# Encoder layer with product-key experts on one core: two of five dense tiles keep their sum in PSUM over all rounds, and the first U products do not wait for the last store of gates

## The chip, the cores and the metric

The kernel runs on one core of one Trainium2 chip. The metric is the device time of one execution in microseconds (us), the median of three timed runs. One more execution was recorded by the hardware profiler; every row below is from that one.

## What is computed

One encoder layer on two batches with the same weights: a prompt of 256 positions and a sample of 1024, of width 1024. First a token mixing (differential attention beside a Fourier mixing), then PEER, a retrieval over 128 x 128 experts of one neuron each, with a LayerNorm behind either. The change touches PEER only:

```
def chunk(xc):
    q = (xc @ wq).reshape(TOKEN_BLOCK, PEER_HEADS, 2, PEER_HALF)
    sc = jnp.einsum('thcd,hcnd->thcn', q.astype(jnp.float32), subkeys.astype(jnp.float32))
    s_top, i_top = lax.top_k(sc, PEER_TOPK)
    ...
    best, pos = lax.top_k(cand, PEER_TOPK)
    eidx = jnp.take_along_axis(cidx, pos, axis=-1)
    g = jax.nn.softmax(best, axis=-1)
    act = jax.nn.gelu(jnp.einsum('td,thkd->thk', xc, u[eidx]).astype(jnp.float32))
    coef = (g * act).astype(xc.dtype)
    return jnp.einsum('thk,thkd->td', coef, v[eidx])
```

So each token has 8 heads x 16 = 128 experts of 16384, and the sum of their V rows, weighted by gate times GELU, is added to x.

## The kernel before

The ten tiles of 128 tokens are treated in two ways. Five tiles (two of the prompt, three of the sample, `NG`) are *gathered*: GpSimd fetches the U row and then the V row of each of the 128 slots by indirect DMA into a ring of row buffers, and VectorE makes one dot product (line 1786) or one multiply-add (line 1797) of 128x1024 per slot. The other five (`ND`) are *dense*: for every expert of the 16384 the product with U is computed, multiplied by a gate that is zero for nearly all tokens, and multiplied by V. The gates are spread to a table in DRAM before (`spread_gates`), one store of 4 MB per half tile.

**The mixed rounds.** 32 rounds run dense and gathered work beside each other. A round `q` takes four columns of 128 experts (`e` = 0 to 3; `c = 4q + e`). TensorE computes four *products* of U with the 640 dense tokens (`activations`, line 1335, 48 matmuls each, into `act_psum[e % 2]`, which is `twin[0]` for even and `twin[1]` for odd `e`) and then the *sums* with V (`sums`, line 1346): for each dense tile `t` and each `e` one *part* of six matmuls of 512 columns. Both operands are split in a high and a low half, so there are three terms. U comes in by SP's queue (`load_u`, line 535), ScalarE rounds its high half (`u_hi`), VectorE takes the low one (`u_lo`, line 1577); V likewise (lines 545, 1583). ScalarE applies the GELU (`gelu`), VectorE multiplies by the gates (`gated_part`, line 1820), ScalarE rounds the result (`gated_hi`), VectorE takes the rest (`lo_part`, line 1825). At the end of a round VectorE adds the five sums from PSUM to x in SBUF (`add`, line 1832, 128x1024 each).

PSUM holds four buffers of 128x1024 (`twin[0]` to `twin[3]`), and tile `t` sums into `acc[t]`. In the kernel before every tile starts anew in every round; tiles 0 to 3 use the four buffers and tile 4 uses `twin[2]` again.

VectorE's list of a round is written by hand in `DVE_ORDER`: `1` is one item of the gathered work (a slot, or a piece of a top-k search called look), `g`, `l`, `u`, `v` are the steps above for the expert of that number, `a0` to `a3` are adds, `*` is what items are left, and `p` at the head is the last add of the round before. The five gathered groups' halves begin at the rounds in `HALF_AT` (0, 6, 12, ...): U rows of a group in one half, V rows in the next. The searches of two tiles (`HELD`) run in these rounds too; their scores wait in DRAM (`held_scores`) and are fetched by `load_held` on SP's queue, which runs in order.

**How the stage starts.** `started` is raised by VectorE once x is transposed and split. `g_out[0]` and `g_out[1]` count the stores of gates from the two halves of `spread`; `spread[1]` lies where `ah`, `al` and the x of the gathered group (`xcur`, in `peer_sb`) will be, `spread[0]` where `uh[0]` will be. ScalarE waits for all three before its first `u_hi`, and copies x to `xcur` (`load_x`) behind it; VectorE's rounds wait for that copy (`x_cur`).

## Time and profile before

| | |
|---|---|
| three timed runs | 3517.49, 3519.7, 3522.6 us, median 3519.7 |
| the profiled execution | 3513.76 us, its span 3512.0 us |
| TensorE (PE) busy | 3006.5 us, 86% of the span |
| VectorE (DVE) busy | 3026.5 us, 86% |
| ScalarE (ACT) busy | 952.8 us, 27% |
| GpSimd (POOL) busy | 1951.7 us, 56% |
| DMA | 956.86 MB, mean 272 GB/s |
| mixed rounds on TensorE | from 1658.47 us of the span to the 3470s |
| the adds of line 1832 | 160, 191.6 us in all, 1214 ns each |

The busy shares are averages over stages of different kind. The mixed rounds take the second half of the span, and it is the waits in them that tell what the change can move. A busy time of TensorE is modelled at its end, so a matmul that begins before the one ahead of it is shown as finished is nothing unusual.

### The profile page before, as it was taken

The page shows a single profiled execution, that of the slowest core. Times are in us where ns is not written, and L with a number is a line of the kernel's source. Part 1 is how long each engine was busy: PE and PEld are TensorE (multiplying, and loading weights), DVE is VectorE, ACT ScalarE, POOL GpSimd, SP SyncE. Part 2 cuts the span into 40 slices and gives each one's busy share as a digit, 9 for nine tenths or more (in the row PEclk, how much of TensorE's full clock was granted, in tenths as well). Part 3 has the DMA queues.
Part 4 walks back from the last instruction along what each step waited for, and adds up shares of the span by engine and source line. Part 5 has one row for each costly group of instructions (what it writes and reads, how often), then busy time and mean ns, then how long its engine had stood idle before and what let it go on. Part 6 is the DMA issues. An engine that isn't in the chain of part 4 may idle for free.

```text
span 3512.0 us, 44656 instructions
## 1 busy us (share of the span) xinstructions
PE 3006.5 (86%) x15310; PEld 2402.0 (68%) x15310; DVE 3026.5 (86%) x5625; ACT 952.8 (27%) x1604; POOL 1951.7 (56%) x1628
## 2 busy tenths in 40 slices
PE   8899994877995017876999999999999999999995
PEld 5454442554484016665998888888989899998985
DVE  5359789998998998884999899989898999989999
ACT  1310011563011008775213121212222122222211
POOL 0005777433566618894444554557666667666662
PEclk9799997999997559998999999999999999999998
DMA  8108999546999704558887888889999899999995
GB/s 272 46 31 291 376 399 394 165 132 231 315 351 401 310 0 96 121 121 235 288 290 274 323 282 300 276 297 348 339 333 351 318 351 343 344 341 334 355 322 201
DMA packets 449500, 956.86 MB, mean 272 GB/s; under 512 B 193648, under 2 KB 220400, under 8 KB 448752
## 3 DMA queue, kind: packets, MB, share of 16 engines
q0 software_dynamic: 184320, 671.17, 52.9%
q1 hardware_dynamic: 264944, 282.56, 24.1%
q8 instruction: 146, 2.39, 0.3%
q14 instruction: 90, 0.74, 0.1%
HBM read 902.24 MB, written 51.38 MB: 272 GB/s over the span
## 4 chain that ended last, share of the span: by engine, by line
PE 40%; DVE 8%; DMA 4%; issue 3%; ACT 0%; POOL 0%; SPq 0%; DVEq 0%; POOLq 0%; ACTq 0%
PE twin L1335 20%; PE twin L1346 19%; DVE peer_sb L1797 2%; DVE xln L1797 1%; DMA spread_gates<-big 1%; DVE vl_sb L1583 1%; DVE ul_sb L1577 1%; DMA spread_gates<-wbuf 1%; DMA xln<-in_pv,idx_sb 1%; DVE gate_sb L1820 1%; DVE xln L1832 1%; DMA peer_sb<-in_pv,idx_sb 1%; PE twin L1304 0%; DVE al_sb L1825 0%; DMA look_sb<-held_scores 0%
## 5 line engine op out<-in xcount | busy, mean ns | idle before, releaser
L1335 PE MATMUL twin<-xh_sb,uh_sb 128*128 128x320 f32 x2048 | 471.9, 312 | 52.0 <-DVE ul_sb L1577 43.8
L1335 PE MATMUL twin<-xl_sb,uh_sb 128*128 128x320 f32 x2048 | 469.5, 311 | 0.0
L1335 PE MATMUL twin<-xh_sb,ul_sb 128*128 128x320 f32 x2048 | 468.9, 310 | 0.0
L709 POOL DMA_INDIRECT late_sb<-in_pv,idx_sb x212 | 306.3, 1445 | 181.2 <-DVE xln L1797 65.1
L1346 PE MATMUL twin<-vh_sb,ah_sb 128*128 128x512 f32 x1280 | 395.8, 391 | 7.1 <-issue 6.7
L1346 PE MATMUL twin<-vl_sb,ah_sb 128*128 128x512 f32 x1280 | 394.9, 390 | 0.0
L1346 PE MATMUL twin<-vh_sb,al_sb 128*128 128x512 f32 x1280 | 394.6, 390 | 0.0
L709 POOL DMA_INDIRECT late_sb<-in_pu,idx_sb x210 | 293.9, 1400 | 170.5 <-DVE big L1786 111.5
L1335 PEld LDWEIGHTS twin<-xh_sb,uh_sb 128*128 128x128 f32 x2048 | 344.9, 189 | 60.0 <-issue 58.1
L1335 PEld LDWEIGHTS twin<-xl_sb,uh_sb 128*128 128x128 f32 x2048 | 344.5, 189 | 0.0
L1335 PEld LDWEIGHTS twin<-xh_sb,ul_sb 128*128 128x128 f32 x2048 | 344.1, 189 | 0.0
L683 POOL TENSOR_SCALAR big<-small,big 128x128 f32<-128x128 f32 x288 | 258.0, 906 | 118.5 <-ACT big L722 89.2
L722 ACT ACTIVATE gate_sb<-twin 128x640 f32<-128x640 f32 x128 | 88.8, 694 | 745.2 <-PE twin L1335 744.8
L631 POOL DMA_INDIRECT big<-in_pv,idx_sb x184 | 187.8, 1021 | 168.6 <-issue 57.0
L1346 PEld LDWEIGHTS twin<-vh_sb,ah_sb 128*128 128x128 f32 x1280 | 238.0, 188 | 58.3 <-issue 11.8
L1346 PEld LDWEIGHTS twin<-vh_sb,al_sb 128*128 128x128 f32 x1280 | 240.4, 188 | 50.3
L1346 PEld LDWEIGHTS twin<-vl_sb,ah_sb 128*128 128x128 f32 x1280 | 240.4, 188 | 50.3
L1786 DVE CUSTOM_DVE_ANT_0 late_sb<-late_sb,peer_sb 128x1024 f32<-128x1024 f32 x210 | 251.2, 1220 | 18.8 <-DMA late_sb<-in_pu,idx_sb 18.7
L709 POOL DMA_INDIRECT xln<-in_pv,idx_sb x114 | 170.8, 1499 | 104.9 <-DVE peer_sb L1797 44.9
L722 ACT ACTIVATE big<-twin 128x512 f32<-128x512 f32 (+1 forms) x226 | 126.5, 589 | 356.7 <-PE twin L1079 113.0
L709 POOL DMA_INDIRECT xln<-in_pu,idx_sb x116 | 161.5, 1392 | 108.3 <-DVE big L1786 78.7
L1832 DVE TENSOR_TENSOR xln<-xln,twin 128x1024 f32<-128x1024 f32 x160 | 191.6, 1214 | 32.9 <-PE twin L1346 30.3
(264 smaller groups left out, 6306.3 us busy)
## 6 DMA issues: line engine op xcount, KB each, us to landing
u_raw<-in_ut SPq DMA_DIRECT2D x128, 512.0 KB, 7.2
v_raw<-in_pv SPq DMA_DIRECT2D x128, 512.0 KB, 9.0
spread_gates<-wbuf SPq DMA_DIRECT2D x5, 4096.0 KB, 20.9
spread_gates<-big SPq DMA_DIRECT2D x5, 4096.0 KB, 20.8
gate_sb<-spread_gates SPq DMA_DIRECT2D x64, 320.0 KB, 6.2
big<-spread_gates SPq DMA_DIRECT2D x64, 320.0 KB, 5.0
wbuf<-in_dft_sample SPq DMA_DIRECT2D x4, 2048.0 KB, 19.2
xln<-in_x SPq DMA_DIRECT2D x10, 512.0 KB, 7.7
```

Source lines behind the costliest of these rows:

```text
L631: pool.indirect_dma_start(row_p(n), None, (pu, pv)[v], bass.IndirectOffsetOnAxis(ap=idx[:, t, c:c + 1], axis=0))\
L683: last = pool.tensor_scalar(hot[:, 0, 4 * (b % 2) + k, :], iota_row, slot_t[:, 0, t:t + 1], slot_t[:, 2, t:t + 1], ALU.is_equal, ALU.mult)
L709: pool.indirect_dma_start(ring[k], None, (pu, pv)[v], bass.IndirectOffsetOnAxis(ap=idx[:, NG_P + g, c:c + 1], axis=0))\
L722: return nc.scalar.activation(dst, src, func, **kw)
L1335: last = nc.tensor.matmul(act_psum[e % 2][:, h, 0:HN], lhs[k_u][:, k, :], rhs[:, k, h * HN:(h + 1) * HN], start=(k == 0 and rhs is xh and ...
L1346: last = nc.tensor.matmul(acc[t][:, 512 * h:512 * h + 512], lhs[:, e, toks], rhs[:, e, 512 * h:512 * h + 512], start=(e == 0 and n == 0), ...
L1577: nc.vector.tensor_tensor(ul_sb[k][:, :], u_raw[k][:, :], uh_sb[k][:, :].bitcast(F32), ALU.subtract)\
L1583: nc.vector.tensor_tensor(vl[:, e, :], vr[:, e, :], vh[:, e, :].bitcast(F32), ALU.subtract)\
L1786: nc.vector.tensor_tensor_reduce(ring[k], ring[k], xcur, 1.0, 0.0, ALU.mult, ALU.add, act[:, c:c + 1]).then_inc(row_used[k], 1)
L1797: nc.vector.scalar_tensor_tensor(out=into, in0=ring[k], scalar=coef[:, c:c + 1], in1=into, op0=ALU.mult, op1=ALU.add).then_inc(row_used[k], 1)
L1820: nc.vector.tensor_tensor(hid[c % 2], hid[c % 2], g_in_two[c % 2], ALU.mult).then_inc(gated, 1)
L1832: nc.vector.tensor_tensor(xn[:, NG + t, :], xn[:, NG + t, :], acc[t][:, :], ALU.add).then_inc(y_add, 1)
```

## The change

- `WHOLE = 2`: dense tiles 0 and 1 open their sum in the first round (`first`) and close it in the last (`final`). They stay in `twin[2]` and `twin[3]` all the time. `NA = 3` adds per round are left, for tiles 2, 3 and 4, in `twin[1]`, `twin[0]` and again `twin[1]`. The two whole tiles are added once, behind the last round (`add_whole`).
- TensorE's order in `sums`: tiles 0 and 1 for three experts, tile 2, tile 3, then the fourth expert of tiles 0 and 1, then tile 4. Its rounds are now one, a loop of ten times three, and one (before: a loop of ten times three, and two).
- The waits: tile 2 waits for the GELU of the fourth expert, tile 4 for the add of tile 2, the next round's first product for the add of tile 3, its second product for that of tile 4.
- `DVE_ORDER` ends in `1 1 a0 1 1 1 a1 *`, where `a0` and `a1` are now tiles 2 and 3.
- The start: ScalarE waits for `started` alone before the first `u_hi`; the copy of x with its wait for the last store stands behind the first GELU. SP issues the last store of gates ahead of the held scores and the first V.
- The second fetch of held scores moves from round 6, behind the V loads, to the end of round 5.

```
-acc = [twin[2], twin[3], twin[0], twin[1], twin[2]]
+acc = [twin[2], twin[3], twin[1], twin[0], twin[1]]
...
-             "a0 a1 1 1 a2 1 1 1 a3 *")
+             "1 1 a0 1 1 1 a1 *")
...
             load_u(1)
+            store_gates(ND - 1, 1)
             sp.wait_ge(held_out, 16 * NH)
             load_held(0)
             for e in range(ROUND):
                 load_v(0, e)
-            store_gates(ND - 1, 1)
...
+                for n in range(1, NH):
+                    if q == HELD_AT[n] - 1:
+                        load_held(n)
...
                 gelu(0)
+                if q == 0:
+                    act_e.wait_ge(g_out[1], 16 * (ND + 1))
+                    load_x(0)
                 gated_hi(0)
...
             act_e.wait_ge(started, 1)
-            for m in range(2):
-                act_e.wait_ge(g_out[m], 16 * (ND + 1))
             for c in range(3):
                 u_hi(c)
-                if c == 0:
-                    load_x(0)
...
                 if e < 2:
-                    pe.wait_ge(y_add, q * ND + (e + 3))
+                    pe.wait_ge(y_add, q * NA + (ND - 1 + e))
...
-                pe.wait_ge(y_add, q * ND + ND)
-                for t in range(2):
+                for t in range(WHOLE):
                     for e in range(ROUND - 1):
                         if t == 0:
                             ready(e)
                         part(t, e)
-                ready(ROUND - 1)
-                for t in range(2):
-                    part(t, ROUND - 1).then_inc(y_mm, 1)
-                for t in range(2, ND):
-                    if t < 4:
-                        pe.wait_ge(hid_done, q * ROUND + (t + 3))
-                    else:
-                        pe.wait_ge(y_add, q * ND + (ND + 1))
+                pe.wait_ge(hid_done, q * ROUND + (ROUND + 2))
+                for t in range(WHOLE, ND - 1):
                     for e in range(ROUND):
+                        if t == WHOLE and e == ROUND - 1:
+                            ready(e)
                         last = part(t, e)
                     last.then_inc(y_mm, 1)
+                for t in range(WHOLE):
+                    last = part(t, ROUND - 1)
+                    if final:
+                        last.then_inc(y_mm, 1)
+                pe.wait_ge(y_add, q * NA + (ND + 1))
+                for e in range(ROUND):
+                    last = part(ND - 1, e)
+                last.then_inc(y_mm, 1)
...
+            def add_whole(t):
+
+                dve.wait_ge(y_mm, (NR - 1) * NA + NA - 1 + t + 1)
+                nc.vector.tensor_tensor(xn[:, NG + t, :], xn[:, NG + t, :], acc[t][:, :], ALU.add)\
+                    .then_inc(wholes, 1)
+                dve.wait_ge(wholes, t + 1)
```

What stands on ScalarE at the start of the mixed rounds before (`uh_sb` is the high half of U, `peer_sb<-xln` the copy of x, `gate_sb<-twin` the GELU, `ah_sb` the rounded result):

```order
L722 ACTIVATE uh_sb_65<-u_raw_71 128x1024 [waits g_out1,u_in0,g_out0,started]
L722 ACTIVATE peer_sb<-xln 128x1024
L722 ACTIVATE uh_sb_66<-u_raw_72 128x1024 [waits u_in1]
L722 ACTIVATE uh_sb_67<-u_raw_73 128x1024 [waits u_in2]
L722 ACT_TABLE_LOAD
L722 ACTIVATE gate_sb<-twin 128x640 [waits h_mm]
```

And in the changed kernel, at the same place:

```order
L726 ACTIVATE uh_sb_65<-u_raw_71 128x1024 [waits u_in0,started]
L726 ACTIVATE uh_sb_66<-u_raw_72 128x1024 [waits u_in1]
L726 ACTIVATE uh_sb_67<-u_raw_73 128x1024 [waits u_in2]
L726 ACT_TABLE_LOAD
L726 ACTIVATE gate_sb<-twin 128x640 [waits h_mm]
L726 ACTIVATE peer_sb<-xln 128x1024 [waits g_out1]
```

The copy has moved behind three high halves, the table load and the first GELU, and takes the wait for the last store with it.

VectorE's list at the end of round 0 before, from the last low half of U to the third add (`L1786` is a slot and its reading of the accumulator, `L1601` to `L1606` a piece of a search, `L1832` an add):

```order
L1577 TENSOR_TENSOR ul_sb_68<-u_raw_71,uh_sb_65 128x1024 [waits uh_done,chain]
L1786 ISA late_sb,big<-late_sb,peer_sb 128x1024 [waits row_in_p3]
L1786 ISA late_sb,big<-late_sb,peer_sb 128x1024 [waits row_in_p4]
L1832 TENSOR_TENSOR xln<-xln,twin 128x1024 [waits y_add,y_mm] x2
L1786 ISA peer_sb,big<-peer_sb 128x1024 [waits row_in_p0]
L1601 MAX look_sb<-look_sb 128x8 [waits chain] x2
L1603 MAX_INDEX look_sb<-look_sb 128x8 [waits chain] x2
L1832 TENSOR_TENSOR xln<-xln,twin 128x1024 [waits y_add,y_mm,chain]
```

And in the changed kernel:

```order
L1584 TENSOR_TENSOR ul_sb_68<-u_raw_71,uh_sb_65 128x1024 [waits uh_done,chain]
L1793 ISA late_sb,big<-late_sb,peer_sb 128x1024 [waits row_in_p3]
L1793 ISA late_sb,big<-late_sb,peer_sb 128x1024 [waits row_in_p4]
L1793 ISA peer_sb,big<-peer_sb 128x1024 [waits row_in_p0]
L1608 MAX look_sb<-look_sb 128x8 [waits chain] x2
L1610 MAX_INDEX look_sb<-look_sb 128x8 [waits chain] x2
L1840 TENSOR_TENSOR xln<-xln,twin 128x1024 [waits y_add,y_mm,chain]
```

The pair of adds is gone, and the first add left stands where the third stood, for tile 2 in both kernels.

SP's queue at the end of round 5 before (`v_raw` is V, `look_sb<-held_scores` the held scores):

```order
L535 DMA u_raw_73<-in_ut 128x1024 [waits h_mm]
L540 DMA big<-spread_gates 128x640 [waits gated]
L545 DMA v_raw<-in_pv 128x1024 [waits y_mm] x4
L550 DMA look_sb<-held_scores 128x2048 [waits retrieved]
L535 DMA u_raw_71<-in_ut 128x1024 [waits h_mm]
```

And in the changed kernel:

```order
L539 DMA u_raw_73<-in_ut 128x1024 [waits h_mm]
L544 DMA big<-spread_gates 128x640 [waits gated]
L554 DMA look_sb<-held_scores 128x2048 [waits retrieved]
L549 DMA v_raw<-in_pv 128x1024 [waits y_mm] x4
L539 DMA u_raw_71<-in_ut 128x1024 [waits h_mm]
```

The held scores have moved ahead of the four V loads, which wait for the end of the round's sums.

## Rows read from the trace of the kernel before

**Rows 1.** Busy time by stretch: us, then each engine, granted clock, DMA share, GB/s

```profile
core 0: us, PE busy (x) PEld busy (x) DVE busy (x) ACT busy (x) POOL busy (x), PEclk, DMA share, GB/s
1716.06:2415.12 699.06, 673.61 (x3746) 611.15 (x3745) 635.02 (x1039) 164.35 (x200) 358.56 (x265) 0.99 0.84 296
2415.12:3418.97 1003.85, 999.67 (x5618) 911.79 (x5617) 921.11 (x1075) 240.95 (x291) 683.45 (x460) 1.00 0.93 340
3418.97:3512.00 93.03, 55.35 (x312) 50.31 (x311) 84.38 (x88) 11.83 (x15) 26.24 (x19) 0.82 0.55 209
...
2026.00:2032.00 6.00, 5.06 (x21) 5.09 (x22) 6.00 (x16) 3.22 (x4) 5.39 (x3) 0.55 1.01 367
```

**Rows 2.** Timeline of SP's queue: start, us, issue

```profile
1688.83 0.33 SPq L535 DMA_DIRECT2D u_raw<-in_ut  x1
...
1716.06 1.82 SPq L545 DMA_DIRECT2D v_raw<-in_pv  x4
...
1771.44 2.28 SPq L545 DMA_DIRECT2D v_raw<-in_pv  x4
...
1997.18 2.94 SPq L545 DMA_DIRECT2D v_raw<-in_pv  x4
...
2063.48 2.30 SPq L545 DMA_DIRECT2D v_raw<-in_pv  x4
...
2350.58 2.88 SPq L545 DMA_DIRECT2D v_raw<-in_pv  x4
...
2415.12 1.92 SPq L545 DMA_DIRECT2D v_raw<-in_pv  x4
```

**Rows 3.** TensorE's waits from 1716 to 3419: us in total, times, longest

```profile
PE twin L1335 <- DVE ul_sb L1577: 14.3, 2, 7.6
PE twin L1335 <- issue: 7.7, 9, 1.6
PE twin L1346 <- issue: 6.7, 10, 1.6
```

**Rows 4.** Timeline of TensorE in round 6, idle time before in brackets

```profile
2026.94 0.87 PE L1335 MATMUL twin<-xh_sb,uh_sb 128*128 128x320 f32 x2 [7.64 <-DVE ul_sb L1577]
```

**Rows 5.** Timeline of VectorE at the head of round 6

```profile
2002.81 1.22 DVE L1832 TENSOR_TENSOR xln<-xln,twin 128x1024 f32<-128x1024 f32 x1
...
2014.57 0.49 DVE L1601 MAX8 look_sb<-look_sb 128x8 f32<-128x128 f32 x2 [4.59 <-DMA look_sb<-held_scores]
```

**Rows 6.** Timeline of VectorE at the end of round 0, its first four adds

```profile
1703.84 2.35 DVE L1832 TENSOR_TENSOR xln<-xln,twin 128x1024 f32<-128x1024 f32 x2
...
1708.17 1.20 DVE L1832 TENSOR_TENSOR xln<-xln,twin 128x1024 f32<-128x1024 f32 x1
...
1712.72 1.21 DVE L1832 TENSOR_TENSOR xln<-xln,twin 128x1024 f32<-128x1024 f32 x1
```

**Rows 7.** Timeline of VectorE at the head of round 12

```profile
2354.95 1.22 DVE L1832 TENSOR_TENSOR xln<-xln,twin 128x1024 f32<-128x1024 f32 x1 [1.12 <-ACT peer_sb L722]
2362.37 1.28 DVE L1786 CUSTOM_DVE_ANT_0 peer_sb<-peer_sb 128x1024 f32<-128x1024 f32 x1 [6.20 <-DMA peer_sb<-in_pu,idx_sb]
```

**Rows 8.** Timelines at the start of the mixed rounds: TensorE, VectorE, ScalarE

```profile
1658.47 0.90 PE L1335 MATMUL twin<-xh_sb,uh_sb 128*128 128x320 f32 x2 [29.44 <-DVE ul_sb L1577]
...
1631.99 3.10 DVE L1769 TENSOR_SCALAR xln<-xln 128x1024 f32<-128x1024 f32 x5 [0.16 <-DVE xl_sb L1763]
...
1665.57 1.22 DVE L1786 CUSTOM_DVE_ANT_0 peer_sb<-peer_sb 128x1024 f32<-128x1024 f32 x1
...
1663.33 1.06 ACT L722 ACTIVATE uh_sb<-u_raw 128x1024 fp32r<-128x1024 f32 x1 [4.51 <-DMA u_raw<-in_ut]
1664.41 1.28 ACT L722 ACT_TABLE_LOAD   x1
1667.71 0.71 ACT L722 ACTIVATE gate_sb<-twin 128x640 f32<-128x640 f32 x1 [2.02 <-PE twin L1335]
```

**Rows 9.** DMA issues from 1625 to 1660: KB each, us to landing

```profile
spread_gates<-big SPq DMA_DIRECT2D x1, 4096.0 KB, 27.1
```

**Rows 10.** The page's DMA issues over the whole span

```profile
spread_gates<-big SPq DMA_DIRECT2D x5, 4096.0 KB, 20.8
```

More of the change, by code:

```diff
@@ L76 @@
 NR = NK // ROUND
+WHOLE = 2
 U_SLOTS = 3
@@ L569, in _ @@
                         load_v(q, e)
-                for n in range(1, NH):
-                    if q == HELD_AT[n]:
-                        load_held(n)
                 for k in range(ROUND):
@@ L1338, in activations, with sums @@
                 last.then_inc(h_mm, 1)
-            def sums(q):
+            def sums(q, first, final):
                 def part(t, e):
                     toks = slice(t * P, (t + 1) * P)
+                    begins = e == 0 and (t >= WHOLE or first)
+                    ends = e == ROUND - 1 and (t >= WHOLE or final)
                     for n, (lhs, rhs) in enumerate(((ah, vh), (ah, vl), (al, vh))):
@@ L1347, in part @@
                                 acc[t][:, 512 * h:512 * h + 512], lhs[:, e, toks],
-                                rhs[:, e, 512 * h:512 * h + 512], start=(e == 0 and n == 0),
-                                stop=(e == ROUND - 1 and n == 2))
+                                rhs[:, e, 512 * h:512 * h + 512], start=(begins and n == 0), stop=(ends and n == 2))
                     return last
@@ L1857, in peer_round @@
                         if q:
-                            add(q - 1, ND - 1)
+                            add(q - 1, NA - 1)
                     elif what[0] == "g":
@@ L1883, in _ @@
                 ln_stats(t)
-            for t in range(ND):
-                if t == ND - 1:
-                    add(NR - 1, t)
-                dve.wait_ge(y_add, ND * NR + t + 1)
+            for k in range(NA - 1):
+                dve.wait_ge(y_add, (NR - 1) * NA + ND + k + 1)
+                ln_stats(NG + WHOLE + k)
+            for t in range(WHOLE):
+                add_whole(t)
                 ln_stats(NG + t)
+            add(NR - 1, NA - 1)
+            dve.wait_ge(y_add, NR * NA + ND)
+            ln_stats(NG + ND - 1)
             ln_apply(5, NT_P, NT, y_done, 2, 64, gains_s)
```

31 lines of the change are left out of this document (17 added, 14 removed).

## Prediction

> **What bounds the kernel now.** I read the stretches first. From the end of mixed round 0 to the end of round 30 (32 rounds, counted from 0) TensorE is busy 673.6 of 699.1 us in twelve rounds and 999.7 of 1003.9 us in the eighteen after them; VectorE is at 91 and 92 per cent beside it [rows 1]. TensorE bounds the stage, and what can be won is only the time in which it waits. The queue of SP gives that time exactly, because its V loads start when the last sum of a round is done. One undisturbed round is 1771.44 - 1716.06 = 55.38 us [rows 2]. Twelve such rounds would be 664.6 us, eighteen 996.8; so the first twelve hold 34.5 us of excess and the last eighteen 7.0 [rows 1]. Two rounds hold 20 us of it: round 6 takes 66.3 us and round 12 64.5 (10.9 and 9.2 too many) [rows 2]. The other ten early ones hold 14.4, or 1.4 each.
>
> Inside a round, the last product ends at 1688.83 and the round at 1716.06 [rows 2]: 27.2 us for 20 parts (five tiles by four experts, six matmuls each), 1.36 us a part; the four products take the other 28.15, 7.04 each.
>
> Then who is late: TensorE's waits of the stage are 14.3 us in two pieces for the low half of U on VectorE, and 7.7 and 6.7 us in 19 small pieces at the head of a product or of a part [rows 3]. The larger of the two, 7.64 us, stands in round 6 [rows 4]; in the 6 us around its end the granted clock is 0.55, near the lower of the two levels, 1.2 GHz [rows 1], which costs about 2 us more. For the small pieces the trace names no releaser. VectorE is the likely one, since its work can run behind the round: the last add of round 5 starts 5.6 us after the round's end (2002.81 against 1997.18) [rows 2, 5].
>
> **The change, part by part.**
>
> *Two adds fewer a round.* Tiles 0 and 1 stay in PSUM, so VectorE loses two adds of 1.15 us each back to back (the pair takes 2.35, one alone 1.20) [rows 6] in each of the rounds 0 to 30: 2.3 us of a round's 55.4. TensorE's own matmuls are the same 312 a round. In the ten ordinary early rounds the excess is 1.4 us a round, less than the 2.3 freed; but VectorE also idles there, 64.0 us in twelve rounds or 5.3 a round [rows 1], mostly for gathered rows, and some freed time will only lengthen those waits. The parts also change places: the fourth expert's first part moves from 8.2 us after the last product to 12.2 us after it, which helps the 6.7 us group. Some of the gaps sit at the head of a round, where VectorE is not asked for anything new, and these I leave. I take 11 of the 14.4 us; bounds 5 (half of the freed time lost to gathers) and 13.
>
> *The held scores are fetched at the end of round 5, not after the V loads of round 6.* In round 6 VectorE stands 4.59 us for them, ahead of its first multiplication by gates [rows 5], and their 1 MB lies in the queue with V and the gathered rows. Add the 2.3 us freed in round 5. 4.6 + 2.3 is 6.9 of the 7.64 us wait, and with a gap under one or two microseconds the slow clock should not follow (another 2 us). The megabyte now competes in round 5, where I leave 1 us. Of 10.9 us I take 8; bounds 5 and 10.
>
> *Round 12.* There VectorE adds tile 4 4.4 us after the round's end, having waited for ScalarE's copy of the next x, and then stands 6.20 us for the first gathered row of the new group [rows 7]. That row cannot be asked for before VectorE frees its buffer, so the two freed adds move the whole chain by 2.3 us, and up to 1 more because round 11 begins less late. The gather's latency stays. I take 3.5 of 9.2; bounds 2 and 7 (7 if the gap becomes short enough to keep the clock at 2.4 GHz).
>
> *The last eighteen rounds.* VectorE already waits for TensorE there, so freed time is idle time. Only the later place of the fourth expert's parts can help: 2.5 of 7.0, bounds 0 and 5.
>
> *The start.* Now ScalarE waits for the last store of gates before it rounds the first U, and TensorE stands 29.44 us [rows 8]. After the change the first product needs U, its high half and its low half; VectorE is free at 1631.99 + 3.10 = 1635.1 [rows 8], and the low half, an operation of the size of an add, takes it 1.2, so TensorE starts at about 1636.5, 22 us earlier. Most of it is given back. The third product needs the third U, which may be fetched only once the store has landed, and the copy of x now stands on ScalarE behind the third U, a table load and the first GELU, while VectorE can touch no slot before that copy. The store took 27.1 us with 4 MB ahead of it, against 20.8 for its like [rows 9, 10]; with 1 MB ahead 20.8 + 6.3/4 = 22.4, from an issue near 1626.2, so it lands at 1648.6. Behind it now lie the held scores, V, two gate rows and the third U, 4.4 MB, and the first five gathers, 2.6 MB, run beside them. At 340 GB/s for a share of 0.93, or 366 at full [rows 1], the third U lands between 1660.6 (gathers last) and 1667.7 (gathers first). I take 1664.0, the middle; it was rounded at 1663.33. From there: 1.06 for the rounding, 1.28 for the table load, 0.71 for the GELU, and 1.06 for the copy, which has the rounding's shape: VectorE's first slot starts near 1668.2 against 1665.57 [rows 8], 2.6 us later. From that slot to the first add were 1703.84 - 1665.57 = 38.3 us [rows 6, 8]; the new first add stands two items later (2.0 us), takes 1.2, and tile 4's 5.44 us come after it: 46.9 us, round 0 ends at 1715.1 instead of 1716.06. So 22 us of earlier start leave **1 us**; bounds -2.7 and +4.4 by the two landings.
>
> A page of the Trainium skill bears on this place: "DMA: Bandwidth & Descriptors", section "Queues, rings and completion order", says that a DMA engine takes turns between the queues that have work, packet by packet. By it the gathers would halve the rate of SP's queue from their first packet, and the third U would land in the later half of my interval, near 1665; round 0 would end at about 1716, no gain.
>
> *The new waits.* Tile 2 and tile 4 now share a buffer, and tile 4 needs tile 2's add. That add may start when tile 2 is done, 13.6 us before the round's end, and must be over 5.44 us before it. In round 0 the old third add starts at 1708.17 [rows 6]; two adds fewer ahead of it put the new first one at 10.2 us before the end, over at 9.0: 3.5 us to spare. The new second add (tile 3, needed by the next round's first product) is the old fourth, at 1712.72 less 2.3, over 4.4 us before its need. Tile 4's add must be over 7.04 us into the next round; the latest now starts at 5.6 [rows 5], before the 2.3 us are taken off: over at 4.5 or so. All three cost nothing, but each window is smaller than it was (the old first add could be 5.4 us later than it is).
>
> *The tail.* From the last V load to the end are 93.0 us, in which VectorE is busy 84.4 and TensorE 55.4 [rows 1]. The last round has the same five adds (two of them move behind it), so I take 0, give or take 0.5.
>
> **Sum.** 1 + 11 + 8 + 3.5 + 2.5 = 26 us. The profiled execution took 3513.8 us (span 3512.0), so it would take 3487.8. The median of the three timed runs is 3519.7, 5.9 above it; I forecast **3494 us** there. All low bounds together give 9 us, all high ones 39.
>
> **Rivals.**
> 1. *Freed time turns into waits for gathered rows.* For it: 5.3 us a round are idle already and the ring has five buffers in those rounds. Against: the waits come at few places, and the delays that TensorE sees come before the adds. Start 0, early rounds 5, round 6 5, round 12 2, the rest 0: 12 us, 3508.
> 2. *The start keeps more.* If the gathers come last and VectorE's list in round 0 turns out to have room, 5 to 7 us remain of 22, and the rest is as forecast: 31, so 3488.
> 3. *The small gaps are TensorE's own (its loop, its instruction supply) and not VectorE's.* Then the adds gain nothing in ordinary rounds, and only a late row or the held scores move: 6 us or less, 3514 to 3520, no change that can be told.
> 4. *The new wait of tile 4 decides, slower.* Place: the head of tile 4. TensorE pays for each microsecond by which tile 2's add ends later than 5.44 us before the round's end. To lose the 26 us and 7 more over 31 rounds takes 1.1 us a round; the add would have to start 5.6 us before the end, not 10.2, which takes 4.6 us of gather waits between the fourth expert's low part and that add in nearly every round: 3527. For it: five slots stand there in a row. Against: the whole round has 5.3 us idle, spread. The Trainium skill's page "PSUM — Partial Sum Buffer", in "Summary: rules for kernel authors", speaks for this side: "Evacuate promptly". Here that would mean that two parked tiles leave too few buffers; the windows above say that they are enough.
>
> **Chances and range.** A measurement of this kernel tells 0.2 per cent (7 us) from no change. Forecast 0.62; rival 1 0.14; rival 2 0.08; rival 3 0.09; rival 4 0.07. All of the first three are faster by over 7 us: 0.84; same 0.09; slower 0.07. The range 3479 to 3511 holds the forecast, rivals 1 and 2, and leaves out rival 4 and most of 3.
>
> **What the new profile would show.** There are 62 adds fewer (two a round in 31 rounds); the first product starts near 1636 and the second gap, 7 to 12 us, comes before the third; round 0 ends within 3 us of 1716; no wait for held scores in round 6, whose length falls to about 58; round 12 at about 61; rounds 1 to 5 and 7 to 11 at 55.4 to 56. VectorE waits for TensorE at its first add in the late rounds. I am wrong if gaps stand at the head of tile 4 or of the first or second product of a round, or if VectorE's idle time for gathered rows grows by as much as was freed.

## Result and the profile after

| | before | changed |
|---|---|---|
| timed side by side, 20 runs each | 3511.93 us (3501.15 to 3524.13) | 3504.57 us (3486.37 to 3516.98) |
| ratio | 1 | **0.9977, 95% interval 0.9966 to 0.9987** |
| span of the profiled execution | 3512.0 us | 3501.7 us |

The change makes the kernel faster by 7.4 us, 4.6 to 11.9 by the interval. I had forecast 26. The time of 3504.6 lies in my range, but the gain is little over a quarter of the forecast one: the sum was wrong, and the terms tell where. Timed in four sets, the kernel before had medians of 3511.9 to 3516.0 against the 3519.7 that I started from; each ratio below is against runs of the same set.

The stretches from the end of round 0, cut where SP issues the V loads, and the tail (columns as in [rows 1]):

```profile
1724.08:2403.71 679.63, 668.68 (x3744) 610.46 (x3742) 608.51 (x1013) 166.62 (x200) 354.01 (x264) 0.99 0.86 302
2403.71:3409.39 1005.68, 998.70 (x5618) 912.22 (x5619) 880.61 (x1039) 241.51 (x291) 671.99 (x462) 1.00 0.93 341
3409.39:3501.70 92.31, 55.34 (x312) 50.30 (x310) 84.71 (x88) 11.96 (x15) 22.41 (x18) 0.83 0.53 199
```

What comes ahead of the mixed rounds is the same program in both, but ends at slightly different times. I therefore count the start from TensorE's transposes of x, the last common mark. First row before, second row changed (its view ends inside the group of 40):

```profile
1624.45 4.58 PE L1318 MATMUL twin<-ident,xln 128*128 128x128 f32 x40 [0.69 <-ACT big L722]
```

```profile
1626.18 4.04 PE L1321 MATMUL twin<-ident,xln 128*128 128x128 f32 x35 [0.69 <-ACT big L726]
```

| us | before | changed | difference | forecast |
|---|---|---|---|---|
| transposes to end of round 0 | 91.61 | 97.90 | **+6.3** | -1 |
| ten ordinary early rounds, over 55.38 each | 14.4 | 3.4 | -11.0 | -11 |
| round 6 | 66.3 | 60.3 | -6.0 | -8 |
| round 12 | 64.5 | 62.2 | -2.4 | -3.5 |
| last eighteen | 1003.85 | 1005.68 | **+1.8** | -2.5 |
| tail | 93.0 | 92.3 | -0.7 | 0 |
| sum | | | -12.0 | -26 |

The common part was 1.7 us longer in the changed kernel's execution (1626.18 against 1624.45); -12.0 + 1.7 is the span's 10.3.

**The start after.** SP's queue, from the first U to the fourth:

```profile
1627.56 0.83 SPq L539 DMA_DIRECT2D u_raw<-in_ut  x2
1628.44 0.44 SPq L527 DMA_DIRECT2D spread_gates<-big  x1
1628.92 20.31 SPq L554 DMA_DIRECT2D look_sb<-held_scores  x1
1649.27 2.45 SPq L549 DMA_DIRECT2D v_raw<-in_pv  x4
1651.77 0.48 SPq L544 DMA_DIRECT2D gate_sb<-spread_gates  x1
...
1652.78 1.12 SPq L539 DMA_DIRECT2D u_raw<-in_ut  x2
```

The store went out ahead of the held scores and V, as planned, but the issue of the held scores behind it took 20.31 us, and V, the gate rows and two U queued behind that. The DMA issues of 1625 to 1670 (KB each, us to landing) show the store as fast as I had put it (22.4), landing at 1650.7, and the held scores slow:

```profile
spread_gates<-big SPq DMA_DIRECT2D x1, 4096.0 KB, 22.3
look_sb<-held_scores SPq DMA_DIRECT2D x1, 1024.0 KB, 25.9
```

TensorE's first product and its two gaps; ScalarE's third rounding and its copy of x; VectorE's first slot, the low half of the fourth U and the first add:

```profile
1638.17 0.87 PE L1338 MATMUL twin<-xh_sb,uh_sb 128*128 128x320 f32 x2 [7.41 <-issue]
...
1672.46 0.87 PE L1338 MATMUL twin<-xh_sb,uh_sb 128*128 128x320 f32 x2 [17.44 <-ACT gate_sb L726]
...
1687.88 0.87 PE L1338 MATMUL twin<-xh_sb,uh_sb 128*128 128x320 f32 x2 [5.68 <-DVE ul_sb L1584]
```

```profile
1669.24 1.06 ACT L726 ACTIVATE uh_sb<-u_raw 128x1024 fp32r<-128x1024 f32 x1 [33.58 <-DMA u_raw<-in_ut]
...
1672.21 1.05 ACT L726 ACTIVATE peer_sb<-xln 128x1024 f32<-128x1024 f32 x1
```

```profile
1673.30 1.22 DVE L1793 CUSTOM_DVE_ANT_0 peer_sb<-peer_sb 128x1024 f32<-128x1024 f32 x1 [1.74 <-ACT peer_sb L726]
...
1686.57 1.21 DVE L1584 TENSOR_TENSOR ul_sb<-u_raw,uh_sb 128x1024 fp32r<-128x1024 f32 x1
...
1713.65 1.20 DVE L1840 TENSOR_TENSOR xln<-xln,twin 128x1024 f32<-128x1024 f32 x1
```

The granted clock in the fourth product and in the sums behind it:

```profile
1687.88:1696.85 8.97, 8.97 (x49) 8.97 (x50) 8.97 (x12) 4.92 (x6) 2.72 (x2) 0.79 0.90 314
1696.85:1724.08 27.23, 27.23 (x122) 22.52 (x121) 25.13 (x62) 3.34 (x4) 12.69 (x11) 1.00 0.75 251
```

TensorE starts 20 us earlier than before [rows 8] and ends the round later. The third product waits for the third U, rounded at 1669.24, and for the first GELU, which stands behind that rounding and the table load in ScalarE's list. The fourth does not wait for U's landing but for its low half, which stands in VectorE's list 13.27 us behind the first slot (1686.57 - 1673.30). So the round's end is 1673.30 + 13.27 + 1.31 + 8.97 + 27.23 = 1724.08. Of the 8.97 us, 1.93 are the slow clock after the gap (7.04 at the full clock). The first add, 1713.65, is 10.4 us before the end, so tile 4's path, on which I had put the end of the round, is not the one that ends last.

**The rounds after.** V loads at the ends of rounds 5, 6, 11 and 12, and TensorE's gaps in rounds 6 and 12:

```profile
2001.95 1.75 SPq L549 DMA_DIRECT2D v_raw<-in_pv  x4
2062.20 1.80 SPq L549 DMA_DIRECT2D v_raw<-in_pv  x4
...
2341.53 1.75 SPq L549 DMA_DIRECT2D v_raw<-in_pv  x4
2403.71 2.50 SPq L549 DMA_DIRECT2D v_raw<-in_pv  x4
```

```profile
2026.15 0.87 PE L1338 MATMUL twin<-xh_sb,uh_sb 128*128 128x320 f32 x2 [3.12 <-DVE ul_sb L1584]
...
2367.80 0.87 PE L1338 MATMUL twin<-xh_sb,uh_sb 128*128 128x320 f32 x2 [5.19 <-DVE ul_sb L1584]
```

The gap of round 6 is 3.12 us where it was 7.64 [rows 4], and the wait for the held scores [rows 5] is gone. What VectorE waits for there now are gathered V rows, three waits of 1.81, 1.21 and 1.27 us before its first multiplication by gates (before, two of 2.41 and 1.26 us stood there besides the held wait); the first and the last:

```profile
2010.00 0.76 DVE L1801 TENSOR_SCALAR peer_sb<-late_sb,big 128x1024 f32<-128x1024 f32 x1 [1.81 <-DMA late_sb<-in_pv,idx_sb]
...
2017.61 1.28 DVE L1804 SCALAR_TENSOR_TENSOR xln<-xln,big 128x1024 f32<-128x1024 f32 x1 [1.27 <-DMA xln<-in_pv,idx_sb]
```

In round 12 the first gathered row is waited for 3.80 us (6.20 before [rows 7]). GpSimd's issue of that gather, before and changed, and VectorE's slot that waits for it:

```profile
2353.31 1.33 POOL L709 DMA_INDIRECT peer_sb<-in_pu,idx_sb  x1 [6.67 <-DVE peer_sb L1797]
```

```profile
2343.56 1.33 POOL L713 DMA_INDIRECT peer_sb<-in_pu,idx_sb  x1 [7.25 <-DVE peer_sb L1804]
```

```profile
2350.23 1.23 DVE L1793 CUSTOM_DVE_ANT_0 peer_sb<-peer_sb 128x1024 f32<-128x1024 f32 x1 [3.80 <-DMA peer_sb<-in_pu,idx_sb]
```

Counted from the end of round 11 (2350.58 and 2341.53), the row was asked for at 2.73 us before and at 2.03 us here, and the slot started at 11.79 and at 8.70. So only 0.7 us of the 3.1 come from asking earlier; from the issue to the slot it took 6.67 us instead of 9.06.

From 1724 to 3410 VectorE waits for TensorE at its adds (us in total, times, longest; before, 30.3 us in 15 times):

```profile
DVE xln L1840 <- PE twin L1351: 105.4, 29, 6.5
```

TensorE's other gaps of the stage, eight of ten (0.35 us at 2906.66 and 0.32 at 3073.39 are left out):

```profile
1890.89 0.56 PE L1338 MATMUL twin<-xh_sb,uh_sb 128*128 128x320 f32 x2 [0.70 <-issue]
...
2063.11 0.55 PE L1338 MATMUL twin<-xh_sb,uh_sb 128*128 128x320 f32 x2 [0.94 <-issue]
...
2230.48 0.55 PE L1338 MATMUL twin<-xh_sb,uh_sb 128*128 128x320 f32 x2 [0.97 <-issue]
...
2404.62 0.56 PE L1338 MATMUL twin<-xh_sb,uh_sb 128*128 128x320 f32 x2 [0.94 <-issue]
2572.93 0.56 PE L1338 MATMUL twin<-xh_sb,uh_sb 128*128 128x320 f32 x2 [1.91 <-DVE xln L1840]
2739.90 0.55 PE L1338 MATMUL twin<-xh_sb,uh_sb 128*128 128x320 f32 x2 [0.57 <-issue]
...
3206.49 0.54 PE L1338 MATMUL twin<-xh_sb,uh_sb 128*128 128x320 f32 x2 [0.97 <-issue]
3242.95 0.56 PE L1338 MATMUL twin<-xh_sb,uh_sb 128*128 128x320 f32 x2 [1.95 <-DVE xln L1840]
```

All but the one at 3206.49 stand at the head of round 4, 7, 10, 13, 16, 19, 22, 25 and 28: every third, where TensorE's loop of three rounds turns. In the last six of those nine rounds (13 to 28) they sum to 6.0 us of the 8.9 by which the last eighteen exceed 996.8. This pattern is the second thing to explain.

### The profile page after: what moved, and what is told of

It reads as the page before. It is cut to its first block, busy times and chain, and to the rows that moved or that the text cites. A ratio compares the mean times of both kernels' runs of the same rounds, so it can differ in the third digit from the quotient of the medians.

```text
span 3501.7 us, 44469 instructions
## 1 busy us (share of the span) xinstructions
PE 3006.6 (86%) x15310; PEld 2406.1 (69%) x15310; DVE 2957.5 (84%) x5563; ACT 955.6 (27%) x1604; POOL 1926.6 (55%) x1628
## 4 chain that ended last, share of the span: by engine, by line
PE 46%; DVE 3%; DMA 3%; issue 1%; SPq 1%; POOL 0%; ACT 0%; POOLq 0%; DVEq 0%; ACTq 0%
PE twin L1351 23%; PE twin L1338 23%; DMA spread_gates<-wbuf 1%; SPq L554 1%; DMA late_sb<-in_pu,idx_sb 0%; DMA u_raw<-in_ut 0%; PE twin L1307 0%; DMA xln<-in_pv,idx_sb 0%; DVE peer_sb L1804 0%; DVE small L1406 0%; DVE xln L1793 0%; DVE xln L1418 0%; DMA peer_sb<-in_pv,idx_sb 0%; DVE xln L1416 0%; DVE ul_sb L1584 0%
## 5 line engine op out<-in xcount | busy, mean ns | idle before, releaser
L713 POOL DMA_INDIRECT late_sb<-in_pu,idx_sb x210 | 303.7, 1446 | 167.5 <-DVE big L1793 108.0
L635 POOL DMA_INDIRECT big<-in_pv,idx_sb x184 | 187.6, 1019 | 171.3 <-issue 55.4
L713 POOL DMA_INDIRECT xln<-in_pv,idx_sb x114 | 159.1, 1395 | 116.9 <-DVE peer_sb L1804 56.1
L1840 DVE TENSOR_TENSOR xln<-xln,twin 128x1024 f32<-128x1024 f32 x96 | 116.5, 1214 | 113.1 <-PE twin L1351 107.2
```

The source lines that it names most:

```text
L635: pool.indirect_dma_start(row_p(n), None, (pu, pv)[v], bass.IndirectOffsetOnAxis(ap=idx[:, t, c:c + 1], axis=0))\
L713: pool.indirect_dma_start(ring[k], None, (pu, pv)[v], bass.IndirectOffsetOnAxis(ap=idx[:, NG_P + g, c:c + 1], axis=0))\
L1840: nc.vector.tensor_tensor(xn[:, NG + t, :], xn[:, NG + t, :], acc[t][:, :], ALU.add).then_inc(y_add, 1)
```

## The experiments

The same division for every run. "Start" is from the transposes to the end of round 0; "ten" the excess of the ten ordinary early rounds. The stretches and the span are of one profiled execution each, the ratio is of all runs. Where the program of a stretch is the same it still differs: the ten rounds have 14.4 us of excess before and 12.0 in e2, the last eighteen take 1005.7 us in the changed kernel and 1008.7 to 1010.6 in e1, e5 and e7, which differ from it in the start alone. So a few us of difference in those two stretches show little by themselves. The start is steadier: 91.5 to 92.6 in the six kernels with the old one, 96.6 to 98.2 in the five with the new one.

| | start | ten | round 6 | round 12 | last 18 | span | ratio (95%) |
|---|---|---|---|---|---|---|---|
| before | 91.6 | 14.4 | 66.3 | 64.5 | 1003.9 | 3512.0 | 1 |
| changed | 97.9 | 3.4 | 60.3 | 62.2 | 1005.7 | 3501.7 | 0.9977 (0.9966, 0.9987) |
| e1 start as before | 92.6 | 1.9 | 58.3 | 63.5 | 1010.6 | 3496.1 | 0.9965 (0.9952, 0.9978) |
| e2 start alone | 97.4 | 12.0 | 68.0 | 63.8 | 1004.9 | 3515.3 | 1.0030 (1.0017, 1.0043) |
| e5 store last | 94.3 | 4.1 | 62.1 | 62.8 | 1010.2 | 3504.1 | 0.9986 (0.9975, 0.9996) |
| e7 early U and copy | 91.2 | 4.7 | 61.2 | 62.7 | 1008.7 | 3494.5 | 0.9950 (0.9936, 0.9963) |
| e4 PSUM alone | 92.3 | 5.3 | 66.0 | 63.5 | 1009.5 | 3506.8 | 0.9997 (0.9985, 1.0008) |
| e3 held alone | 92.3 | 10.2 | 63.5 | 65.1 | 1004.6 | 3505.3 | 0.9979 (0.9968, 0.9991) |
| e8 two adds back | 96.6 | 14.5 | 62.7 | 63.7 | 1016.1 | 3523.8 | 1.0041 (1.0027, 1.0054) |
| e9 loop of six | 97.7 | 2.6 | 60.9 | 63.0 | 1008.8 | 3506.3 | one run |
| e10 no loop | 98.2 | 1.5 | 60.9 | 63.5 | 1000.7 | 3494.1 | 0.9949 (0.9936, 0.9962) |
| e11 before, no loop | 92.0 | 10.4 | 67.7 | 63.3 | 999.5 | 3498.4 | 0.9974 (0.9965, 0.9983) |
| e12 e7 and no loop | 91.4 | 2.6 | 61.5 | 62.4 | 999.8 | 3487.4 | 0.9933 (0.9919, 0.9946) |
| e13 e1 and no loop | 91.5 | 1.4 | 60.9 | 62.8 | 1002.8 | 3489.8 | 0.9925 (0.9911, 0.9938) |

### The start

**e1**: the changed kernel with the start as before, on both queues.

```
-            store_gates(ND - 1, 1)
             sp.wait_ge(held_out, 16 * NH)
             load_held(0)
             for e in range(ROUND):
                 load_v(0, e)
+            store_gates(ND - 1, 1)
...
-                if q == 0:
-                    act_e.wait_ge(g_out[1], 16 * (ND + 1))
-                    load_x(0)
...
             act_e.wait_ge(started, 1)
+            for m in range(2):
+                act_e.wait_ge(g_out[m], 16 * (ND + 1))
             for c in range(3):
                 u_hi(c)
+                if c == 0:
+                    load_x(0)
```

> The changed kernel with the start of the mixed rounds as it was before: ScalarE waits for the stores of gates, copies x behind the first U, and SP issues the held scores and V ahead of the last store. Mark: from the transposes of x on TensorE to the end of round 0, 91.6 us before and 97.9 in the changed kernel. Theory A (the new start alone costs the 6.3 us): the mark returns to 91 to 92, rounds 1 to 30 take 1685 us as in the changed kernel, and the kernel is 6 us faster than the changed one, 0.9960 of before. Rival B (the sums kept in PSUM lengthen round 0 by their own order): the mark stays near 98 and the ratio near 0.9977.

**e2**: the reverse edit, the new start on the kernel before.

> The kernel before with the new start alone (waits and SP's order), five adds a round. Theory A: the mark is 97 to 99 us instead of 91.6, the rounds after it take 1703 us as before, so 5 to 7 us slower, ratio 1.0015 to 1.002. Rival C (TensorE's lead of 22 us counts for something once its rounds are longer): the mark is below 95 and the ratio within 0.1 per cent of 1.

**e5**: the changed kernel with only SP's order as before (the first hunk of e1).

> The changed kernel with one thing back: SP issues the held scores and V ahead of the last store of gates, while ScalarE keeps its new waits (no wait ahead of the first U, the copy of x behind the first GELU). Theory E (SP's queue is what the start lost: the issue of the held scores took 20.3 us behind the store, and 3 MB of held scores and V then stood ahead of the third U): the third U is rounded near 39 us after the transposes as before, SP's issue of the held scores takes under 1 us, the mark is 92.5 to 94.5 (the copy still stands behind the table load and the GELU, 2 us), 4 us faster than the changed kernel. Rival F (the copy of x behind the GELU is the loss): the mark stays above 96.

With the old start the round's end is back (92.6); the new start alone makes the kernel before 0.3% slower, with an interval that excludes no change (I had expected 0.15 to 0.2%). By the stretch, both say the same from either side: the start costs 5 to 6 us. The time of e1 alone would not show it: 3500.8 us, a ratio of 0.9965 where I expected 0.9960, and its interval overlaps that of the changed kernel; its last eighteen rounds took 4.9 us more. e5 has SP's part: with the store behind V the start is 94.3, so some 3.6 us of the 6.3 are SP's order. The rest is the place of the copy on ScalarE: the third U is rounded 39.2 us after the transposes (38.9 before), but VectorE's first slot comes 2.2 us later than before. I expected e5 to be 4 us faster than the changed kernel; its ratio is 0.9986, no difference that can be told, with 4.5 us more in its last eighteen rounds.

**e7**: SP's order as before, the third U issued right behind the store, the copy of x ahead of the third rounding.

```
+            sp.wait_ge(started, 1)
+            load_u(2)
             sp.wait_ge(g_out[1], 16 * (ND + 1))
             for c in range(2):
                 load_gates(c)
-            sp.wait_ge(started, 1)
-            load_u(2)
...
             for c in range(3):
+                if c == 2:
+                    act_e.wait_ge(g_out[1], 16 * (ND + 1))
+                    load_x(0)
                 u_hi(c)
```

> The changed kernel with its early first U, but SP issues held scores and V ahead of the last store as before and the third U right behind that store, and ScalarE copies x ahead of the third U's high half. Theory E' (two delays made the new start a loss: the third U behind 3 MB, the copy behind the third U, table load and GELU): the third U is rounded within 3 us of the store's landing, VectorE's first slot starts 38 to 40 us after the transposes instead of 41.1 before, the mark falls to 87 to 90 (91.6 before, 97.9 changed), 8 to 10 us faster than the changed kernel, ratio 0.995 to 0.9955. Rival F' (the start is bound by VectorE's list and the gathered rows, whatever U does): the mark stays at 91 to 93, as with the old start, ratio 0.9965.

SP's issue of the third U, VectorE's first slot and the low half of the fourth U:

```profile
1627.42 22.52 SPq L539 DMA_DIRECT2D u_raw<-in_ut  x1
```

```profile
1660.45 1.22 DVE L1793 CUSTOM_DVE_ANT_0 peer_sb<-peer_sb 128x1024 f32<-128x1024 f32 x1 [4.19 <-DMA peer_sb<-in_pu,idx_sb]
...
1673.71 1.21 DVE L1584 TENSOR_TENSOR ul_sb<-u_raw,uh_sb 128x1024 fp32r<-128x1024 f32 x1
```

U is no longer late (rounded at 1653.95) and neither is the copy, yet the start is 91.2, no better than the old one; I had expected 87 to 90, and the rival 91 to 93. The first slot waits for the first gathered row, 9.0 us after the store has landed, and the low half follows 13.26 us later, as in the changed kernel. From the slot to the end of round 0 are 50.65 us here and 50.78 there; before they were 50.49 [rows 2, 8], and in all fourteen executions they are 50.5 to 51.9. So this is what bounds round 0 of e7: the last store, the first gather, and VectorE's list up to the fourth low half. An earlier first product is not on it.

### The rounds

**e4**: e1's start, and the held scores fetched in round 6 again; of the change, only the two tiles in PSUM are left. **e3**: the kernel before with nothing but the held scores moved.

```
-                for n in range(1, NH):
-                    if q == HELD_AT[n]:
-                        load_held(n)
...
+                for n in range(1, NH):
+                    if q == HELD_AT[n] - 1:
+                        load_held(n)
```

> The changed kernel without the new start and with the held scores fetched in round 6 as before: the two whole tiles, the new order of parts and of adds alone. Theory: ordinary early rounds (1 to 5 and 7 to 11) have 3 to 4 us of excess over 55.38 each round, all ten together, instead of 14.4; round 6 keeps most of its 10.9 (8 to 10, since 2.3 us of VectorE are freed but the 4.6 us wait for held scores stays); round 12 near 62. In all 14 us faster than before, ratio 0.996 to 0.9965. Rival D (the early gain needs the held scores out of round 6): under 8 us, ratio above 0.9975.

> The kernel before with nothing but the second fetch of held scores moved from round 6, behind the V loads, to the end of round 5; five adds a round, old start. If the fetch alone does what round 6 gained: round 6 falls from 66.3 to 60 to 61, everything else as before, ratio 0.9980 to 0.9988. Rival: without the time freed by the two adds VectorE is still late there by its other work, round 6 stays at 63 or more, ratio 0.999 or above; then the two parts of the change need each other.

The gap of round 6 in e4 and in e3:

```profile
2023.52 0.87 PE L1339 MATMUL twin<-xh_sb,uh_sb 128*128 128x320 f32 x2 [7.97 <-DVE ul_sb L1585]
```

```profile
2020.72 0.87 PE L1335 MATMUL twin<-xh_sb,uh_sb 128*128 128x320 f32 x2 [5.40 <-DVE ul_sb L1577]
```

The freed adds alone leave round 6 at 66.0: VectorE stands in front of the held scores anyway, and freed time becomes idle time. The fetch alone gives 63.5, both together 58.3 (e1) to 62.1 (e5). The two parts need each other there, as the rival of e3 had it.

The times say something that the stretches hide. I expected e4, the two tiles in PSUM alone, to be 14 us faster than before; its ratio is 0.9997 (0.9985 to 1.0008), no change that can be told. In its profile the ten early rounds gained 9.1 us (5.3 against 14.4), and the last eighteen lost 5.7 (1009.5); their largest gap, 2.50 us, stands where TensorE's loop turns, at the head of round 25. e3, which moves one fetch of 1 MB and nothing else, is 0.21% faster, as much as the whole change. It gains 2.8 us in round 6 and 4.2 in the ten others; for the latter I have no cause, and e11 has about the same excess there (10.4) without the fetch moved. With the old start the two together give 0.35% (e1).

**e8**: the changed kernel with two operations of an add's size put back on VectorE in rounds 0 to 30, where the two adds stood before. They compute x * 0 + x, 1.28 us each.

```
-             "1 1 a0 1 1 1 a1 *")
+             "d0 d1 1 1 a0 1 1 1 a1 *")
...
+                nc.vector.scalar_tensor_tensor(out=x, in0=x, scalar=0.0, in1=x, op0=ALU.mult, op1=ALU.add)\
+                    .then_inc(padded, 1)
```

> The changed kernel with two operations of VectorE put back in each of the rounds 0 to 30, where the two adds stood: x of a whole tile plus zero times itself, 128x1024, 1.28 us each, so that the result is unchanged. TensorE's order and waits stay. Theory P (the ordinary early rounds gained because VectorE is free for 2.3 us): their excess comes back, 10 to 15 us over ten rounds against 3.5, and VectorE waits for TensorE's last tile in few of them. Rival Q (they gained because the fourth expert's parts are asked for 4.1 us later): the excess stays under 6. With P the time is 8 to 12 us above the changed kernel, ratio about 1.000; with Q about 0.998.

The excess is back at 14.5, so the later place of the fourth expert's parts does not bring the 11 us without VectorE's time. But it is not made of the same waits. Before, about 6 us of the ten rounds' gaps stood at the head of a part, mostly the fourth expert's first; in e8 none stands there. Instead, the waits for tile 2's add at the head of tile 4, absent in the changed kernel's totals, appear, 6.4 us of them in the ten rounds (waits of the whole stage, and the largest):

```profile
PE twin L1352 <- DVE xln L1841: 10.5, 11, 2.2
```

```profile
2285.88 0.74 PE L1352 MATMUL twin<-vh_sb,ah_sb 128*128 128x512 f32 x2 [2.17 <-DVE xln L1841]
```

That is my rival 4: it was a real mechanism with a place and a price, and 2.56 us more a round are enough to bring it on and to make the kernel 0.4% slower than before. I had expected e8 to be 8 to 12 us above the changed kernel; it is 0.64% above, 22 us, and in its profile these waits are 10.5 us. In the changed kernel the window holds. How much of the 11 us the later place gives beside the freed time, e8 does not tell.

### The gaps at every third round

**e9**: TensorE's loop over six rounds instead of three. **e10**: the thirty middle rounds written out, no loop. **e11**: the kernel before, all 32 written out. Nothing but TensorE's program changes; the edit of e10:

```
-            with pe.Fori(0, (NR - 2) // U_SLOTS) as i:
-                for j in range(1, U_SLOTS + 1):
-                    peer_round(i * U_SLOTS + j, j)
+            for q in range(1, NR - 1):
+                peer_round(q, q)
```

> The changed kernel with TensorE's loop of ten times three rounds written as five times six. Nothing else moves. In the changed kernel 0.3 to 2.0 us of gap stand at the head of rounds 4, 7, 10, ... 28, nine of the ten turns of the loop, 8.6 us in all. Theory L (the gap is TensorE's own, at the turn of its loop): gaps stand at the heads of rounds 7, 13, 19 and 25 alone, and 4, 10, 16, 22, 28 have none. Rival W (the gaps are waits for VectorE's add of tile 4 or 3): they stay where they are.

> The changed kernel with TensorE's thirty middle rounds written out, without a loop. Theory L: no gap at the head of any round but by VectorE (rounds 6 and 12 keep theirs, 3 to 5 us), the last eighteen rounds take 997 to 999 us instead of 1005.7, and the kernel is 8 to 11 us faster than the changed one, ratio 0.995. Rival M (straight code is fetched no faster, and the gaps spread over all rounds): the last eighteen stay above 1004.

> The kernel before with all 32 rounds written out on TensorE instead of a loop over three. Theory L (turns of TensorE's loop cost a gap at the head of a round): the gaps at the heads of rounds 6, 9, 18, 24 and 27, 4.5 us in all, go; the last eighteen rounds fall from 1003.9 to 1000 to 1002, and the ratio is 0.998 to 0.999. The ten ordinary early rounds keep most of their 14.4 us of excess (12 or more), since that came from VectorE's work. Rival (those gaps in the kernel before were VectorE's): no change, ratio 0.9995 to 1.0005.

The gaps of e9 at the heads of rounds 13, 19 and 25, and one inside round 17 (a gap of 0.62 us at the head of round 7 is left out):

```profile
2405.87 0.55 PE L1338 MATMUL twin<-xh_sb,uh_sb 128*128 128x320 f32 x2 [0.69 <-issue]
...
2653.80 0.53 PE L1338 MATMUL twin<-xh_sb,uh_sb 128*128 128x320 f32 x2 [2.25 <-issue]
...
2746.04 0.56 PE L1338 MATMUL twin<-xh_sb,uh_sb 128*128 128x320 f32 x2 [2.36 <-issue]
...
3079.46 0.56 PE L1338 MATMUL twin<-xh_sb,uh_sb 128*128 128x320 f32 x2 [0.87 <-issue]
```

None stands at the heads of rounds 4, 10, 16, 22 or 28 any more: the gaps follow the turns. The time is not shorter for it, as far as one execution tells: in rounds 15, 16, 17 and 27 gaps of 6.3 us in all stand at the head of the fourth product, where the changed kernel has one of 0.97. Without the loop all nine are gone. The two stretches of e10, and its largest gap in the last eighteen rounds:

```profile
1721.36:2401.07 679.71, 669.51 (x3746) 612.14 (x3745) 607.83 (x1013) 166.71 (x200) 358.67 (x264) 0.99 0.86 302
2401.07:3401.76 1000.69, 997.32 (x5618) 912.37 (x5617) 880.71 (x1039) 241.29 (x291) 678.23 (x461) 1.00 0.93 342
```

```profile
2647.28 0.53 PE L1338 MATMUL twin<-xh_sb,uh_sb 128*128 128x320 f32 x2 [2.73 <-issue]
```

The last eighteen take 1000.7 instead of 1005.7 (I had expected 997 to 999), and what is left is 0.63 and 2.73 us at the fourth product of rounds 16 and 17. These two are not in the changed kernel: part of what the turns gave back is lost there again. The timed runs agree with the gain: 0.9949 against 0.9977, with intervals that do not meet. In the kernel before, gaps of 0.78, 1.14, 0.91, 0.27 and 1.36 us stood at the heads of rounds 6, 9, 18, 24 and 27, where its loop turned; in e11 none of them is left, and it is 0.26% faster than before, a little more than expected; its ten early rounds kept 10.4 us of excess, not the 12 that I had asked for. That VectorE is named as releaser in two of the changed kernel's rows (2572.93 and 3242.95) is thus the profile's guess: the first product waits for the add of tile 3, and that was over at 2564.1 and 3239.0; the one just over was tile 4's, for which only the second product waits.

### All together

**e12** is e7 and e10 in one, **e13** is e1 and e10.

> The start of e7_early_u_and_copy together with the written-out middle rounds of e10_no_loop. If the two are independent: from TensorE's transposes of x to the end of round 0 about 91 to 94 us (91.2 in e7), rounds 1 to 12 about 680 to 682, the last eighteen 1001 (1000.7 in e10), and the ratio to the kernel before is 0.9950 less the 0.0028 by which e10 was below the changed kernel, 0.992, about 3487 us. Rival: the written-out rounds gain only in that one build, by where the other work happened to fall; then the last eighteen rounds stay near 1006 to 1009 and the ratio is 0.9945 to 0.996.

> The changed kernel with the start as it was before (as e1) and the thirty middle rounds written out (as e10). If independent: 92 to 93 us from the transposes to the end of round 0, rounds 1 to 12 near 678, the last eighteen 1001 to 1003 against 1010.6 in e1, ratio 0.9965 less 0.0028 = 0.9937, about 3493 us. Rival as for the run beside it: last eighteen near 1008, ratio 0.996. If this one is as fast as e12, no new start is worth anything; if e12 is 0.1 to 0.2% faster, the old start costs what e7 showed.

e13 is the best that I have: 3491.65 us, ratio 0.9925, 0.5% below the changed kernel and outside its interval. The start as it was, the two tiles in PSUM, the earlier fetch, and no loop on TensorE. e12 lies within its interval: beside the old start, that of e7 is worth nothing that can be told, as their stretches say (91.4 and 91.5). What the two tiles in PSUM give without a loop and without the moved fetch was not run, so their share in e13 is open.

## Why the prediction was wrong

- **The start, the step that failed.** I put 1 us of gain, and it lost 6.3; my bound was -2.7. The miss of 7.3 has two halves. The third U: I took the middle of my interval, 1664.0; in the clock of before (less 1.73 for the common part) it was rounded at 1667.5, close to my far bound, which is 3.5 us. V, the gate rows and U were issued only after 1649, U at 1652.78, and the five gathers went out from 1651.89 to 1656.99. I had cited the Trainium skill ("DMA: Bandwidth & Descriptors", "Queues, rings and completion order") for the later half, near 1665; the trace agrees with the direction and came out beyond it, at 1667.5; that turn-taking was the cause, no run isolates. The other half I left out: I took the first add and the parts of tile 4 behind it as the path that ends round 0, and did not look at what else hangs on VectorE's first slot. The fourth product's low half does. At the full clock that path is 13.27 + 1.31 + 7.04 + 27.23 = 48.85 us from the slot, 1.95 more than my 46.9, and after the gap the granted clock is 0.79 over the product, 1.93 more. 3.5 + 1.95 + 1.93 is the miss, to 0.1 us. In the kernel before, the same low half was done at 1680.0 (row below) and needed at 1681.8 (1688.83 less 7.04 [rows 2]), so the trace had shown a slack of 1.8 us. Rival 2 is out as well: no start that was run ends round 0 more than 0.5 us ahead of the 91.6 of before.

```profile
1678.82 1.22 DVE L1577 TENSOR_TENSOR ul_sb<-u_raw,uh_sb 128x1024 fp32r<-128x1024 f32 x1
```

- **Two adds fewer.** 11.0 us of the 14.4, forecast 11. That the freed time is needed, e8 shows; what the new order of parts adds is open. And the term holds for these ten rounds only: e4 has it too and is not faster in time than the kernel before, so an agreement this close is partly luck. Of the 26.5 us that VectorE's early rounds were freed (635.0 to 608.5), 7 became idle time (64.0 to 71.1), so rival 1 was a small part, though its 3508 is nearest to the measured time.
- **Round 6.** 6.0 of 10.9, forecast 8. The held wait went. I had added 4.6 and 2.3 for a gap of 0.7; it is 3.12. The fourth product starts 24.20 us after the end of round 5 instead of 29.76, so 5.6 of the 6.9 us arrived (gathered rows are waited for 4.3 us, against 3.7 before); and TensorE itself was through its third product 1.0 us earlier, which widens the gap. And a gap of 3 us still brings the slow clock: the product behind it takes 8.63 us instead of 7.04, and the round's excess is 4.9.
- **Round 12.** 2.4, forecast 3.5, lower bound 2, and the mechanism was wrong: I had the row asked for 2.3 us earlier and the gather's time unchanged. It was asked for 0.7 us earlier in the round and came 2.4 us faster. In e1, e5, e10 and e13 it was asked for 0.4 to 2.4 us after the end of round 11 and the slot started at 8.6 to 9.0 us in all of them, so asking earlier does not bring this row. What holds it there is open. That the number is near is luck.
- **The last eighteen rounds.** Forecast 2.5 of gain, measured 1.8 of loss. The excess that is not at turns fell from 4.5 to 2.9 us, within my bounds (0 to 5). Those at turns grew from 2.5 to 6.0, which I had as rival 3's subject and put at nothing here. e9 to e11 show that the gaps at turns belong to TensorE's loop, as that rival said; but the ten early rounds did gain, which it denied. Why the turns cost more in the changed kernel (and more still with the old start: 1010.6 in e1) is open.
- **Rival 4** stayed away, and e8 shows how near it was. The Trainium skill's page "PSUM — Partial Sum Buffer", section "Summary: rules for kernel authors", with its "Evacuate promptly" was the argument for it; the changed kernel has no gap at the head of tile 4 (e10 has one, of 0.72 us), so two parked tiles do next to no harm at that place until VectorE carries 2.56 us more a round.
- **What I said the profile would show.** There: the first product (1638.17, near 1636), 62 adds fewer, no held wait, VectorE waiting for TensorE at the adds, rounds 1 to 5 and 7 to 11 at 55.4 to 56.6. Not there: a second gap of 7 to 12 us (17.44, and a third of 5.68), a round 0 within 3 us of 1716, and round 6 at 58 and round 12 at 61 (60.3 and 62.2). And one sign of being wrong stood there: gaps at the head of the first product of nine rounds.

## What to carry to other kernels

When work is started earlier, follow every chain that hangs on the last resource to come, not only the one that ended last before: here the slack of the next one was 1.8 us. Time that is freed on an engine counts only up to its next wait for a transfer, so move the fetch together with the work, and time each part alone: here the fetch by itself was worth the whole change, and the freed adds by themselves nothing that can be told. Where the bound engine shows small gaps at a fixed period, compare the period with its loop first.

## What the runs showed of the hardware

- An issue of SP behind the 4 MB store took 20.31 us for the held scores (20.20 to 20.38 in e2, e8, e9 and e10) and 22.52 us for one U in e7; ahead of the store the same issue of held scores took 0.43 us. In the changed kernel that issue ended at 1649.2, 1.5 us before the store landed, and all that stood behind it in the queue left only then.
- A turn of TensorE's loop cost 0.2 (e7) to 2.5 us (e4) in some iterations and nothing that shows in others, with three rounds of 55 us between. Writing the rounds out removed every gap at a turn and made the kernels 0.26% (e11) and 0.28% (e10) faster.
- After a gap of 3.12 us TensorE's next product (48 matmuls of 320 columns) took 8.63 us instead of 7.04, and after one of 5.68 us 8.97 at a granted clock of 0.79.
- The same program ahead of the mixed rounds reached the transposes between 1619.3 and 1627.3 us of the span in fourteen executions, so a difference of two spans has to be read stretch by stretch.
